# Weight matrices outside the experts stored as one contiguous stretch per partition and piece

## The edit

All matrices that do not belong to an expert are permuted on the host before the launch: for every piece of up to 512 columns, partition p's eight rows stand one behind the other, as the experts' pieces do already. The DMA that loads a piece reads then 128 stretches of 16 KB, in place of 1,024 of 2 KB. The key piece `w_kh` (256 columns), the gate blocks `bd` and the router get the same treatment. Order, slots, semaphores, sizes in SBUF and all arithmetic stay as they are.

```diff
--- before.py
+++ after.py
@@ -135,15 +135,16 @@
     mask_d = din("maskLR", [128, 16 * 2 * 128])
     group_d = din("groups", [128, 2 * 128])
     rope_d = din("rope", [128, 2 * T])
-    mod_w = din("mod_w", [2, D, 6 * D])
-    w_in = din("w_in", [D, 2304])
-    ab_out_w = din("ab_out_w", [D, D])
-    bd_d = din("bd", [16, 128, 128])
-    sgu_in_w = din("sgu_in_w", [D, 2 * D])
+    mod_w = din("mod_w", [2, 12, 128, 4096])
+    w_in = din("w_in", [4, 128, 4096])
+    w_kh = din("w_kh", [128, 2048])
+    ab_out_w = din("ab_out_w", [2, 128, 4096])
+    bd_d = din("bd", [128, 16 * 128])
+    sgu_in_w = din("sgu_in_w", [4, 128, 4096])
     spwT_d = din("spwT", [128, 8 * 128])
     sguc_d = din("sgu_cols", [128, 16])
-    sgu_out_w = din("sgu_out_w", [D, D])
-    router_w = din("router_w", [2, D, NE])
+    sgu_out_w = din("sgu_out_w", [2, 128, 4096])
+    router_w = din("router_w", [2, 128, KC * NE])
 
     moe_w1 = din("moe_w1", [2, NE, 4, 128, 4096])
     moe_w3 = din("moe_w3", [2, NE, 4, 128, 4096])
@@ -220,10 +221,9 @@
         pieces = {}
         held = [0] * 8
 
-        def piece(tag, W2d, c0, ncols, slot):
-            kc = W2d.shape[0] // 128
-            src = W2d.rearrange("(kc p) n -> p kc n", p=128)[:, :, c0:c0 + ncols]
-            pieces[tag] = Piece(src, [P, kc, ncols], slot, held[slot])
+        def piece(tag, W, ncols, slot):
+            src = W.rearrange("p (kc n) -> p kc n", n=ncols)
+            pieces[tag] = Piece(src, [P, KC, ncols], slot, held[slot])
             held[slot] += 1
 
         def moe_pieces(l, ring):
@@ -244,31 +244,31 @@
 
         for i, s in ((0, 4), (1, 0)):
             for h in range(2):
-                piece(f'modc0_{i}_{h}', mod_w[0], i * 1024 + h * 512, 512, s + h)
-        piece('w_q', w_in, 0, 512, 2)
-        piece('w_kh', w_in, 2048, 256, 1)
-        piece('w_kv', w_in, 512, 512, 0)
-        piece('w_xr', w_in, 1024, 512, 2)
-        piece('w_xg', w_in, 1536, 512, 3)
+                piece(f'modc0_{i}_{h}', mod_w[0, 2 * i + h], 512, s + h)
+        piece('w_q', w_in[0], 512, 2)
+        piece('w_kh', w_kh, 256, 1)
+        piece('w_kv', w_in[1], 512, 0)
+        piece('w_xr', w_in[2], 512, 2)
+        piece('w_xg', w_in[3], 512, 3)
         for k, (l, i) in enumerate(MODROWS):
             for h in range(2):
-                piece(f'modr{l}_{i}_{h}', mod_w[l], i * 1024 + h * 512, 512, (4, 0)[k % 2] + h)
+                piece(f'modr{l}_{i}_{h}', mod_w[l, 2 * i + h], 512, (4, 0)[k % 2] + h)
         for i in range(2):
             for h in range(2):
-                piece(f'modc1_{i}_{h}', mod_w[1], i * 1024 + h * 512, 512, (4, 0)[i] + h)
-        piece('w_out0_0', ab_out_w, 0, 512, 0)
-        piece('w_out0_1', ab_out_w, 512, 512, 1)
+                piece(f'modc1_{i}_{h}', mod_w[1, 2 * i + h], 512, (4, 0)[i] + h)
+        piece('w_out0_0', ab_out_w[0], 512, 0)
+        piece('w_out0_1', ab_out_w[1], 512, 1)
         for h in range(2):
-            piece(f'modr0_5_{h}', mod_w[0], 5 * 1024 + h * 512, 512, 2 + h)
+            piece(f'modr0_5_{h}', mod_w[0, 10 + h], 512, 2 + h)
         moe_pieces(0, (0, 1, 4, 5, 2, 3, 6, 7))
         for h in range(2):
-            piece(f'w_u{h}', sgu_in_w, h * 512, 512, h)
+            piece(f'w_u{h}', sgu_in_w[h], 512, h)
         for h in range(2):
-            piece(f'w_v{h}', sgu_in_w, 1024 + h * 512, 512, 2 + h)
-        piece('w_out1_0', sgu_out_w, 0, 512, 0)
-        piece('w_out1_1', sgu_out_w, 512, 512, 1)
+            piece(f'w_v{h}', sgu_in_w[2 + h], 512, 2 + h)
+        piece('w_out1_0', sgu_out_w[0], 512, 0)
+        piece('w_out1_1', sgu_out_w[1], 512, 1)
         for h in range(2):
-            piece(f'modr1_5_{h}', mod_w[1], 5 * 1024 + h * 512, 512, 2 + h)
+            piece(f'modr1_5_{h}', mod_w[1, 10 + h], 512, 2 + h)
         moe_pieces(1, (0, 1, 4, 5, 2, 3, 6, 7))
         order = list(pieces)
         issued = [0]
@@ -1636,7 +1636,7 @@
             e.dma_start(out=grp_before, in_=group_d[:, 128:256]).then_inc(rw_ld, 16)
             e.memset(onesb, 1.0).then_inc(const_ok, 1)
             for l in range(2):
-                e.dma_start(out=rw[:, l], in_=router_w[l].rearrange("(kc p) n -> p kc n", p=128)).then_inc(rw_ld, 16)
+                e.dma_start(out=rw[:, l], in_=router_w[l].rearrange("p (kc n) -> p kc n", n=NE)).then_inc(rw_ld, 16)
             meet(e, 'pool')
             e.wait_ge(xst_ld[2], 16)
             issue(e, 'w_kh')
@@ -1647,7 +1647,7 @@
             e.dma_start(out=kctx, in_=kctx_d[:, :].rearrange("p (k t) -> p k t", t=256)).then_inc(ctx_ld[1], 16)
             for b in range(2):
                 e.dma_start(out=vctx[:, b, :, 0:128], in_=vctx_d[:, b * 256:(b + 1) * 256].rearrange("p (k c) -> p k c", c=128)).then_inc(ctx_ld[2], 16)
-            e.dma_start(out=bdm, in_=bd_d.rearrange("m p q -> p m q")).then_inc(bd_ld, 16)
+            e.dma_start(out=bdm, in_=bd_d.rearrange("p (m q) -> p m q", q=128)).then_inc(bd_ld, 16)
             for it in range(24):
                 i2, tg = it % 2, it % 4
                 if it == 0:
@@ -1846,12 +1846,18 @@
 def _prep_shared(inp):
     f = lambda k: np.ascontiguousarray(np.asarray(inp[k], dtype=np.float32))
     sh = {}
-    sh["mod_w"] = f("mod_w")
+
+    def stretches(w, ncols):
+        n = w.shape[-1] // ncols
+        return np.ascontiguousarray(w.reshape(KC, 128, n, ncols).transpose(2, 1, 0, 3)).reshape(n, 128, KC * ncols)
+
+    sh["mod_w"] = np.stack([stretches(f("mod_w")[l], 512) for l in range(2)])
     w = f("ab_in_w")[0]
     q = w[:, 0:512].reshape(D, 4, 128)
     k = w[:, 512:768].reshape(D, 2, 128)
-    sh["w_in"] = np.ascontiguousarray(np.concatenate([q[:, :, HALVES].reshape(D, 512), w[:, 512:], k[:, :, HALVES].reshape(D, 256)], axis=1))
-    sh["ab_out_w"] = f("ab_out_w")[0]
+    sh["w_in"] = stretches(np.concatenate([q[:, :, HALVES].reshape(D, 512), w[:, 512:]], axis=1), 512)
+    sh["w_kh"] = stretches(k[:, :, HALVES].reshape(D, 256), 256)[0]
+    sh["ab_out_w"] = stretches(f("ab_out_w")[0], 512)
     bd = np.zeros((2, 2, 4, 128, 128), np.float32)
     wa, wx = f("lru_wa")[0], f("lru_wx")[0]
     for dr in range(2):
@@ -1859,13 +1865,13 @@
             for blk in range(8):
                 c, o = blk // 2, (blk % 2) * 64
                 bd[dr, gi, c, o:o + 64, o:o + 64] = wsrc[dr, blk]
-    sh["bd"] = bd.reshape(16, 128, 128)
-    sh["sgu_in_w"] = f("sgu_in_w")[0]
+    sh["bd"] = np.ascontiguousarray(bd.reshape(16, 128, 128).transpose(1, 0, 2)).reshape(128, 2048)
+    sh["sgu_in_w"] = stretches(f("sgu_in_w")[0], 512)
     sh["spwT"] = np.ascontiguousarray(f("sgu_spatial_w")[0].transpose(2, 0, 1).reshape(128, 1024))
 
     sh["sgu_cols"] = np.ascontiguousarray(np.concatenate([f("sgu_ln_g")[0].reshape(8, 128).T, f("sgu_ln_b")[0].reshape(8, 128).T], axis=1))
-    sh["sgu_out_w"] = f("sgu_out_w")[0]
-    sh["router_w"] = f("router_w")
+    sh["sgu_out_w"] = stretches(f("sgu_out_w")[0], 512)
+    sh["router_w"] = np.concatenate([stretches(f("router_w")[l], NE) for l in range(2)])
     for k_ in ("moe_w1", "moe_w3"):
         w_ = f(k_).reshape(2, NE, KC, 128, 4, 512)
         sh[k_] = np.ascontiguousarray(w_.transpose(0, 1, 4, 3, 2, 5)).reshape(2, NE, 4, 128, 4096)
```

## What the kernel has to compute

```python
def adaln(cvec, w, b):                       # w is mod_w[l], 1024 x 6144
    m = jax.nn.silu(cvec) @ w + b
    return jnp.split(m[:, None, :], 6, axis=-1)
...
def ab_project(h, in_w):                     # layer 0: q, k, v, recurrent branch and its gate
    q, k, v, xr, xg = jnp.split(h @ in_w, AB_SPLITS, axis=-1)
...
def block_diag(x, w, b):                     # gate blocks of the recurrence
    y = jnp.einsum('btnc,ncd->btnd', x.reshape(B, T, RNN_BLOCKS, RNN_BLOCK_W), w)
...
def sgu_mixer(h, in_w, in_b, ln_g, ln_b, sp_w, sp_b, out_w):   # layer 1
    u, v = jnp.split(jax.nn.gelu(h @ in_w + in_b), 2, axis=-1)
    v = layer_norm(v, ln_g, ln_b).reshape(B, nc, CHUNK, SGU_GROUPS, SGU_GROUP_W)
    mixed = jnp.einsum('gpq,bnqgc->bnpgc', sp_w, v) + sp_b.T[None, None, :, :, None]
    return (u * mixed.reshape(B, T, SGU_WIDTH)) @ out_w
...
for l in range(DEPTH):
    mp, ms = adaln(c_ctx[None], mod_w[l], mod_b[l]), adaln(c, mod_w[l], mod_b[l])
    h = modulate(x, m[0], m[1])
    o = concatenate([attention, rglru]) @ ab_out_w  if l % 2 == 0 else  sgu_mixer(h, ...)
    x = layer_norm(ALPHA * x + m[2] * o, ln_mix_g[l], ln_mix_b[l])
    f = expert_choice_moe(modulate(x, m[3], m[4]), router_w[l], moe_w1[l], moe_w3[l], moe_w2[l])
    x = layer_norm(ALPHA * x + m[5] * f, ln_ffn_g[l], ln_ffn_b[l])
```

## Where the time went without the edit

| what | value |
| --- | --- |
| time, median of 3 runs | 3370.32 us (3355.88 to 3393.2) |
| span of the profiled execution | 3366.3 us; the cores 3347.7 to 3366.3 us |
| PE busy | 2596.7 us, 77% of the span |
| DVE busy | 1715.1 us, 51% |
| GpSimd's DMA queue (software_dynamic) | 106176 packets, 500.86 MB, 88.3% of 16 engines' span |
| the other large queue (hardware_dynamic) | 17548 packets, 51.54 MB, 4.8% |
| packets under 2 KB / under 8 KB / all | 53588 / 72940 / 123963 |
| chain that ended last | DMA 40%, of that moe_w into wslot 37% and mod_w 1%; PE 36% |
| pieces issued of moe_w, mod_w | 345, 24, of 1024 KB each at the slot |
| pieces issued of w_in, sgu_in_w, ab_out_w, sgu_out_w | 4 and one half-size, 4, 2, 2 |

### Its profile

The page is one execution under the profiler, slowest core; times in us unless marked ns, Lnnn a source line. Parts: engine busy times, 40 slices in busy tenths (PEclk is TensorE's granted clock), DMA queues, the critical chain, the costliest instruction groups (busy, mean ns, idle before and its releaser), DMA issues.

```text
span 3366.3 us, 49766 instructions; the slowest of 8 cores (3347.7 to 3366.3 us)
## 1 busy us (share of the span) xinstructions
PE 2596.7 (77%) x17360; PEld 1602.6 (48%) x17360; DVE 1715.1 (51%) x4362; ACT 824.0 (24%) x1449; POOL 415.5 (12%) x647
## 2 busy tenths in 40 slices
PE   3868472788888888788978846378888988889883
PEld 2443131555655555555643323255555655556550
DVE  0658786544444333334555668653443444434558
ACT  3578451111111111110116646011111111111105
POOL 2401001111111111111000000111111111111004
PEclk9989695899999989998999979699999999999995
DMA  9958989999999999999999975699999999999972
GB/s 208 152 72 119 139 166 166 172 186 186 194 188 193 181 174 174 175 177 174 172 156 108 124 114 109 136 179 194 188 189 189 187 195 187 193 186 186 175 139 100
DMA packets 123963, 555.58 MB, mean 165 GB/s; under 512 B 15382, under 2 KB 53588, under 8 KB 72940
## 3 DMA queue, kind: packets, MB, share of 16 engines
q0 software_dynamic: 106176, 500.86, 88.3%
q1 hardware_dynamic: 17548, 51.54, 4.8%
HBM read 974.49 MB, written 61.92 MB: 308 GB/s over the span
## 4 chain that ended last, share of the span: by engine, by line
DMA 40%; PE 36%; DVE 9%; issue 7%; ACT 5%; POOLq 1%; POOL 1%; DVEq 0%; SPq 0%; another core or an unknown queue 0%; ACTq 0%
DMA wslot<-moe_w 37%; PE ps L928 7%; PE ps L979 7%; PE ps L972 6%; PE ps L993 6%; PE ps L1030 1%; PE ps L536 1%; PE ps L939 1%; DVE hit L1475 1%; DMA wslot<-mod_w 1%; DVE xres L1527 1%; PE ps L715 1%; PE ps L793 1%; POOLq L330 1%; DVE xc L1323 1%
## 5 line engine op out<-in xcount | busy, mean ns | idle before, releaser
L979 PE MATMUL ps<-xgT,wslot 128*128 128x256 bf16 x4096 | 583.9, 290 | 262.9 <-DMA wslot<-moe_w 262.8
L1564 DVE TENSOR_TENSOR hid<-silu,ps 128x256 bf16<-128x256 f32 x512 | 215.4, 421 | 949.9 <-ACT silu L1205 941.8
L1205 ACT ACTIVATE silu<-ps 128x256 f32<-128x256 f32 x512 | 196.7, 384 | 1768.6 <-PE ps L979 1768.4
L979 PEld LDWEIGHTS ps<-xgT,wslot 128*128 128x128 bf16 x4096 | 417.6, 103 | 354.8 <-issue 286.2
L972 PE MATMUL ps<-xgT,wslot 128*128 128x256 bf16 x4096 | 575.8, 287 | 11.3 <-DVE hid L1564 5.1
L993 PE MATMUL ps<-wslot,hid 128*128 128x512 bf16 x2048 | 481.1, 379 | 18.6 <-DVE hid L1564 18.6
L1525 DVE SCALAR_TENSOR_TENSOR xres<-xres,ps 128x512 f32<-128x512 f32 x512 | 348.8, 687 | 253.0 <-PE ps L928 252.5
L928 PE MATMUL ps<-yg,selT 128*128 128x512 bf16 x1920 | 458.6, 379 | 18.1 <-DVE xres L1525 10.9
L972 PEld LDWEIGHTS ps<-xgT,wslot 128*128 128x128 bf16 x4096 | 418.9, 103 | 98.3 <-issue 15.2
L293 POOL DMA_DIRECT2D wslot<-moe_w x345 | 186.3, 540 | 1414.4 <-PE ps L993 689.6
L993 PEld LDWEIGHTS ps<-wslot,hid 128*128 128x128 bf16 x2048 | 199.0, 98 | 260.8 <-issue 23.6
(11 more groups left out here) (266 smaller groups left out, 2527.9 us busy)
## 6 DMA issues: line engine op xcount, KB each, us to landing
wslot<-moe_w POOLq DMA_DIRECT2D x345, 1024.0 KB, 37.1
moe_half<-moe_w POOLq DMA_DIRECT2D x39, 1024.0 KB, 19.3
wslot<-moe_half POOLq DMA_DIRECT2D x39, 1024.0 KB, 29.8
wslot<-mod_w POOLq DMA_DIRECT2D x24, 1024.0 KB, 15.5
xst<-x_in SPq DMA_DIRECT2D x4, 2048.0 KB, 13.9
xres<-x_in SPq DMA_DIRECT2D x16, 512.0 KB, 3.9
xm_rows<-xm_tok SPq DMA_DIRECT2D x32, 256.0 KB, 14.2
y<-xres SPq DMA_DIRECT2D x16, 512.0 KB, 2.6
```

Of the source, the lines that this page charges most:

```text
L979: mm = e.matmul(ps[b][:, 256:512], wslot(p3)[:, dc, fc * 128:(fc + 1) * 128], xgT[e_ % 2][:, dc, :], start=dc == 0, stop=dc == KC - 1)
L1205: e.activation(out=s1[fc % 2], in_=ps[4 + fc % 2][:, 0:256], func=AF.Silu).then_inc(msem['silu'], 1)
L1564: e.tensor_tensor(out=hid[fg % 2][:, fc, :], in0=s1[fc % 2], in1=ps[4 + fc % 2][:, 256:512], op=ALU.mult).then_inc(msem['hid'], 1)
```

## A guess before measuring

The prediction took the expert stream, its DMA engines full, to bound most of the kernel. Terms of 6, 6 and 3 us made 15, plus 1 for smaller loads: 3370 - 16 = 3354 us, range 3325 to 3376.

## Timing with the edit

The edit cost 0.95% of the run time.

The kernel became slower: 3405.45 us (median of 4 runs, 3389.78 to 3407.45) against 3374.89 us for the kernel before, a ratio of 1.0095 with a 95% interval of 1.0054 to 1.0136, so 32 us more (18 to 46). Ratios and intervals leave out the runs in which one die was over 1% longer than the other at a lower granted clock, and of the changed kernel's four runs the one at about 0.90 on all cores took 3389.78 us.

The account below looks back on a forecast made before the run.

Parts of the forecast that it names:

- The sum: Whole kernel: 15 us from start, q projection and x reload, plus 1 us for smaller loads, so 16 us less.
- strongest way to a slower kernel: Stage joints: long stretches delay x, rope tables, row vectors; 5 us or more lost each, near 3380 us; over 1% slower: 0.05.
- First term: Very start, chain standing on mod_w: four modulation pieces at 188 GB/s, not 147, 28.5 us to 22.3, 6 us less.
- Second term: Stage end at w_q and w_kh: faster loads and fewer descriptors shorten GpSimd's 20.99 us drain, 6 us less.
- Third term: L536, where the last modulation pieces share engines with x and row vectors: 3 us less of PE's 20.2 us wait.

## Afterwards

### Why the prediction was wrong

The forecast was 3354 us, 16 us less, with a range of 3325 to 3376 us; the kernel took 3405.45 us, 32 us more than before (ratio 1.0095, 1.0054 to 1.0136). The chances went by whether the time moves by over 1%, and the measured 0.95% lies just inside the band within 1% that had 77 in 100; but the direction was wrong and the time lies outside the range.

**Main cause.** In the stage joint ahead of layer 1's output projection, SyncE loads five row vectors, the last of which the next stage needs at once, while GpSimd loads two modulation pieces and then copies expert pieces to HBM in packets of 32 KB. The two queues take turns packet by packet. The pieces went from 1,024 packets to 128 each, so the queue passed them in few turns and the copies' packets (4.0 us each on average beside the rows, core 5) stood between the rows' packets: the last row landed 49.8 us after its issue, in place of 15.0. With only that pair back in the old form it landed in 12.8 us and the kernel took 3357.46 us, 0.9963 of before; with only that pair in the new form and all else as before the kernel took 1.0141 of before; with no new form at all, but the copies issued ahead of the pair, 1.0098 and 49.6 us for the row; with all in the new form and the copies held until the rows had landed, 0.9994 and 24.3 us.

**The step that failed: the joints.** The sum held nothing for row vectors that land later. The prediction named this as its strongest way to a slower kernel, long stretches taking the engines from x, rope tables and row vectors, but priced it at 5 us or more per joint beyond the gain, ending near 3380 us, which was itself outside its range. One joint alone cost 35 us. The 8 KB packets of the pieces, which the prediction had in mind, account for some 12 us of it and made no loss by themselves (0.9994 of before with the copies held). The larger part is the copies behind the pieces, which the prediction left out: the rows have 40 packets on each of the 16 engines, and in turns by packet what counts is the packets that the other queue starts meanwhile, not its bytes, which did not change. The trace of before showed what copies do to rows that run beside them at a place where no engine waits for them. These are two of its DMA issues over the whole span, core 5:

```profile
row_vb<-rowsrc SPq DMA_DIRECT2D x1, 512.0 KB, 34.8
row_spb<-rowsrc SPq DMA_DIRECT2D x1, 512.0 KB, 46.2
```

They were issued at 1826 us, when GpSimd's queue held almost nothing but copies, and two rows of 512 KB took 34.8 and 46.2 us. With the copies issued ahead of the pieces, the row at the joint took 49.6 us in the old form too. A price of about 31 us above the 15.0 that the joint showed was there to be read.

**Size of the loss.** The joint adds 34 to 41 us per core, and without it the kernel gains 12 us, so a loss of 22 to 29 us is what these two make (an estimate); the measured 32 (18 to 46) holds it. The changed kernel's one run at a granted clock of about 0.90 on all cores took 3389.78 us, 20 above the 3369.5 of before.

**First term, 6 us at the very start: none came.** The forecast was that four modulation pieces would load at the rate of the expert stream, 188 GB/s written in place of 147. The wait for them was 33.17 us before and 34.36 after, 33.5 and 34.5 us in two more kernels with these pieces in the old form and 34.1 and 35.1 in two more with the new. The first 38 us, and stretches inside, of the kernel before and then after on core 5 (length, busy us by engine, PE clock, DMA share, GB/s written):

```profile
0.00:38.00 38.00, 0.44 (x1) 0.18 (x1) 2.45 (x10) 3.29 (x6) 9.41 (x62) 1.00 1.07 171
14.00:22.00 8.00, 0.00 (x0) 0.00 (x0) 0.42 (x4) 0.00 (x0) 0.00 (x0) 1.00 1.15 164
22.00:30.00 8.00, 0.00 (x0) 0.00 (x0) 0.00 (x0) 0.00 (x0) 0.00 (x0) 1.00 1.16 171
```

```profile
0.00:38.00 38.00, 0.45 (x1) 0.18 (x1) 2.24 (x10) 3.29 (x6) 7.21 (x62) 1.00 0.92 171
14.00:22.00 8.00, 0.00 (x0) 0.00 (x0) 0.00 (x0) 0.00 (x0) 0.00 (x0) 1.00 1.02 201
22.00:30.00 8.00, 0.00 (x0) 0.00 (x0) 0.00 (x0) 0.00 (x0) 0.00 (x0) 1.00 1.01 205
```

Both rates were badly chosen. The 147 was the tail of the load; from 22 to 30 us the old form wrote 171 GB/s, and as the source is float32, it read 342. The 188 of the expert stream hides that 25 of that layer's 192 pieces are read from bfloat16 copies: worked out, it reads 188 x (167 x 2 + 25) / 192 = 352 GB/s. So the old form was within 3% of it. After the change the 205 GB/s includes x, whose packets are not converted and now take turns with the pieces until 35 us, where they had been through by about 13: from 22 to 30 us 128 packets that read 16 KB and 144 of 4 KB, 336 GB/s read. The engines ran with less overlap (DMA share 1.01 in place of 1.16), and the sum stayed at 171. The Trainium skill ("DMA: Bandwidth & Descriptors", Measured (HBM→SBUF, 128 partitions, SWDGE, issued from GpSimd)) puts the rate of a core whose neighbour on the same HBM streams too at about 358 GB/s; 342, 352 and 336 read, the second of them an estimate, all lie a little below. What limits the reads was not tried here.

**Second term, 6 us at the q projection: it came in part.** The forecast was a shorter drain of GpSimd, which held the end of the stage, behind the loads of the q and key pieces. PE's wait there was 10.5 us, and 9.3 and 11.2 us in the two other kernels that keep the old form there; it was 1.6, 3.0 and 3.8 us in the three with the new form, so 6 to 10 us less. But the stage itself began less early. From the chains of waits of core 5, before and then after:

```profile
38.06 15.86 DMA xst<-x_in
...
76.57 5.16 PE ps L704 x16
```

```profile
38.71 26.38 DMA xst<-x_in
...
71.60 1.27 ACTq L330
73.12 1.90 PE ps L704 x8
```

GpSimd's drain is gone from this chain, and x and ACT behind it now set the end of the stage, 3.5 us earlier. In two more kernels with the new form the drain still stands there on core 5, 16.5 and 16.9 us in place of 20.99. As the mean of eight cores, PE starts the q projection at 78.4, 78.6 and 78.6 us with the old form and at 73.5, 75.0 and 73.6 us with the new, so 3 to 5 us came by this point of the 12 that the first two terms had promised.

**Third term, 3 us where x is loaded again before the output projection of layer 0: about right.** PE's wait was 20.1 to 21.4 us in the three kernels with the old form there and 14.3 to 18.9 in those with the new one, so 1 to 7 us less.

**Net gain without the joint.** The sum of 16 us was forecast, and with the last pair left alone the kernel gained 12 (6 to 19). That the total is near is in part luck, as the first term gave nothing and the second about half on the path; where the rest of the 12 us arose is not shown. The expert stream itself was rightly taken as untouched: PE waited 262.8 us for it before and 262.3 after.

### What to carry to other kernels

When two DMA queues run side by side, count packets, not bytes: a small load on the path meets nearly one packet of the other queue per packet of its own (117 to 150 here), so making a neighbour's packets fewer and longer can move the load behind what comes next. Before changing a layout, look up in the trace what else is in flight at each stage joint and how long the same small loads take where they run beside it. Background copies belong behind the landing of the loads that a stage start waits for: held back here, with all else changed, they brought the kernel from 1.0095 to 0.9994 of before. Leaving the one pair in its old form did at least as well (0.9963); both together were not run.

### What was not expected of the hardware

A row vector of 512 KB, written in 40 packets of 4 KB per engine together with four others, lands in 9.8 to 15.1 us or in 48.3 to 52.5 us by the size of the packets that another queue sends meanwhile, though the bytes of both queues are the same. A packet of a copy from HBM to HBM, 32 KB written, took 4.0 us on average while rows ran beside it (core 5 of the changed kernel) and 3.7 us in the kernel before, where the rows had landed, so the rows hardly slow the copies; with the copies held back the averages of stretches of 3 us ran from 2.6 to 6.2 us, and what sets this was not found. And 2 KB reads with conversion were hardly slower than 16 KB reads: 342 against an estimated 352 GB/s.
